# Hybrid decoder step: the first gate and up blocks as plain products behind the first layer norm

### Which function is being tuned?

```python
    mix = merge_heads(attn_o, hg_o, hg, hg_norm_g[l], w_out[l])
    x = layer_norm(ALPHA * x + mix, ln1_g[l], ln1_b[l])
    x = layer_norm(ALPHA * x + swiglu(x, w_gate[l], w_up[l], w_down[l]), ln2_g[l], ln2_b[l])

def swiglu(h, wg, wu, wd):
    return (jax.nn.silu(h @ wg) * (h @ wu)) @ wd
```

### Which lines change?

- The first pair of blocks (q = 0, gate, and q = 1, up) is no longer done by 7 products each. PE computes them as plain products, over 16 feature tiles, 2 x 128 columns and 2 token halves, three passes each, in eight PSUM banks. The tiles go in natural order. For feature tile k PE waits for the tile's rest, does the gate's 12 matmuls and, after every odd tile, 12 of the up block; the second half of the up block follows the last tile.
- The two weight blocks are loaded and split during the last four tiles of the output projection, in buffers of their own (`first`, `fh`, `fl`) that lie over the attention output and the weight buffers.
- DVE subtracts the mean in the first norm, one tile ahead of its scaling; POOL keeps its part in the second norm. `xh` and `xl` are made for all 520 columns of each tile.
- The token differences, splits and sums for the block that now comes first in the list (q = 2) wait for PE's counts (`GATE_0`, `UP_LEFT`, `UP_0`), because their buffers lie over those of the first pair. DVE multiplies the first pair straight from PSUM after ACT's SiLU. `ORDER` has 294 entries.
- SP loads the first pair early, block 2 after the last early split, and block 3 after `UP_LEFT` and `UP_0`. The normed tiles are stored in four pieces of four tiles.

```diff
-NP_ = 7 * NQ
+Q0 = 2
+NP_ = 7 * (NQ - Q0)
...
-LOW = places(split_order([("w", 0), ("w", 1), ("xt", 6), ("w", 2), ("xt", 5), ("xt", 7), ("xt", 4)]), S_E)
+LOW = places(split_order([("w", 0), ("xt", 6), ("w", 1), ("w", 2), ("xt", 5), ("w", 3), ("xt", 7), ("w", 4), ("w", 5), ("xt", 4)]), S_E)
...
+GATE_0, UP_LEFT, UP_0 = T_E + 1, T_E + 2, T_E + 3
...
+    first = [at("first0", [P, KD, 2 * P], F32, O_ATT), at("first1", [P, KD, 2 * P], F32, O_RAW)]
+    fh = [at(f"fh{q}", [P, KD, 2 * P], F32R, o) for q, o in enumerate((O_ATT + 2 * HB, O_WH))]
+    fl = [at(f"fl{q}", [P, KD, 2 * P], F32R, o) for q, o in enumerate((O_ATT + 2 * HB + 16384, O_WL))]
...
-        for q in range(NQ):
+        sp.wait_ge(sem("att_in"), NH)
+        sp.dma_start(first[0][:, :, :], wg3[:, :, 0:2 * P]).then_inc(sem("pair_b0"), 16)
+        sp.wait_ge(sem("l_split"), S_E - 1)
+        sp.dma_start(first[1][:, KH:KD, :], wu3[:, KH:KD, 0:2 * P]).then_inc(sem("pair_b1"), 16)
+        sp.wait_ge(sem("l_split"), S_E)
+        sp.dma_start(first[1][:, 0:KH, :], wu3[:, 0:KH, 0:2 * P]).then_inc(sem("w_in1"), 16)
+        for q in range(Q0, NQ):
...
+            if q == 2:
+                sp.wait_ge(sem("l_split"), LOW["c", 1, 0])
+            if q == 3:
+                for c in range(0, KD, 4):
+                    sp.wait_ge(sem("x1_full"), c + 4)
...
+                sp.wait_ge(sem("mm"), UP_LEFT)
...
                 for e in range(2):
-                    stat_square(2 * i + e + 4 * n2, 0)
+                    m = 2 * i + e + 4 * n2
+                    stat_square(m, 0)
+                    if m == 12:
+                        act.wait_ge(sem("pair_b0"), 16)
+                        first_high(0, 0)
+                    if m == 13:
+                        first_high(0, 1)
+                        act.wait_ge(sem("pair_b1"), 16)
+                        act.wait_ge(sem("mm"), T_D2 + 14)
+                        first_high(1, 1)
+        act.wait_ge(sem("w_in1"), count_w(1))
+        act.wait_ge(sem("mm"), T_E)
+        first_high(1, 0)
...
+        high(0)
+        token_high(5)
+        token_high(6)
+        high(1)
+        token_high(7)
+        act.wait_ge(sem("mm"), GATE_0)
+        act.wait_ge(sem("x1_kept"), 64)
+        act.wait_ge(sem("formed"), FORMED["t", 4])
+        for m, h in FIRST_AT:
+            act.activation(gbuf[:, 0, m, h * LIVE:h * LIVE + LIVE], first_bank(0, m, h), ACT.Silu).then_inc(sem("act_took"), 1)
+        token_high(4)
...
+        def first_pair(q, k):
+
+            for m in range(2):
+                for h in range(2):
+                    cols = (LO, HI)[h]
+                    ins = passes(first_bank(q, m, h), fh[q][:, k, P * m:P * m + P], fl[q][:, k, P * m:P * m + P],
+                                 xh[:, k, cols], xl[:, k, cols], k == 0, k == KD - 1)
+            return ins
+
         pe.wait_ge(sem("ln_moments"), 2)
+        for k in range(KD):
+            pe.wait_ge(sem("l_split"), LOW["x1", k])
+            ins = first_pair(0, k)
+            if k == KD - 1:
+                ins.then_inc(sem("mm"), 1)
+            if k % 2 == 1:
+                ins = first_pair(1, k // 2)
+        ins.then_inc(sem("mm"), 1)
+        for k in range(KH, KD):
+            ins = first_pair(1, k)
+        ins.then_inc(sem("mm"), 1)
...
+                    if m >= 12:
+                        first_low(*((0, 0), (0, 1), (1, 1), (1, 0))[m - 12])
...
+        def center(i):
+
+            if i >= 4:
+                dve.wait_ge(sem("x1_full"), i - 3)
+            V.tensor_tensor(lnd1[:, i % 4, S0:NT], sacc[:, i, S0:NT], mu1[:, S0:NT], ALU.subtract).then_inc(sem("centered"), 1)
...
+        center(0)
         for i in range(KD):
-            scaled(0, i)
+            if i + 1 < KD:
+                center(i + 1)
+            scale(i)
             if i >= 1:
                 x1_low(i - 1)
         x1_low(KD - 1)
```

More of the change, by code:

```diff
@@ L82, in split_order @@
 def split_order(weights):
-    order = [("x1", i) for i in range(KD)] + weights + [("w", n) for n in range(3, NP_)]
+    order = [("c", 0, 0), ("c", 0, 1), ("c", 1, 1), ("c", 1, 0)]
+    order += [("x1", i) for i in range(KD)] + weights
+    order += [("w", n) for n in range(len([e for e in weights if e[0] == "w"]), NP_)]
     order += [("hid", k) for k in range(5)] + [("down", 0)] + [("hid", k) for k in range(5, CK)]
@@ L93, in took_order @@
 def took_order():
-    act, dve = [], []
+    act, dve = [("c", j) for j in range(4)], []
     for n in range(NP_ + 2):
@@ L450, in program, with first_bank, count_w, hidden_of @@
     LO, HI = slice(S0, S0 + LIVE), slice(S0 + LIVE, NT)
-    LN_ORDER = [k // 2 + KH * (k % 2) for k in range(KD)]
+    FIRST_K = (slice(0, KH), slice(KH, KD))
+    FIRST_AT = ((0, 0), (1, 0), (0, 1), (1, 1))
+    def first_bank(q, m, h):
+        return (((acc[:, 0, q], acc[:, 1, q]), ((b4, b5)[q], (b6, b7)[q]))[m][h])[:, 0:LIVE]
+    def count_w(q):
+        return FROM_W[q % 2] + 16 * (q // 2 + q % 2)
+    def hidden_of(p):
+        return 4 + 3 * p
     def block_of(q, i):
@@ L744, in _ @@
                         .then_inc(sem(f"{name}{b % 2}"), 16)
[L746 to L758, removed]
+        pool.wait_ge(sem("ln_moments"), 3)
+        for i in range(KD):
+            if i % 4 == 3:
+                continue
+            if i >= 4:
+                pool.wait_ge(sem("y_ready"), i - 3)
+            nc.gpsimd.tensor_tensor(lnd2[:, i % 4, S0:NT], sacc[:, i, S0:NT], mu2[:, S0:NT], ALU.subtract).then_inc(sem("centered"), 1)
         pool.wait_ge(sem("k_out"), 48 * NG)
@@ L1162, in _, with first_high @@
             act.activation(xh[:, k, S0:NT], attn_o[:, k, S0:NT], ACT.Copy).then_inc(sem("att_h"), 1)
+        def first_high(q, j):
+            act.activation(fh[q][:, FIRST_K[j], :], first[q][:, FIRST_K[j], :], ACT.Copy).then_inc(sem("h_split"), 1)
         for n2 in range(4):
@@ L1185, in high @@
                 act.wait_ge(sem("formed"), FORMED["w", q, i])
+            if n == 1:
+                act.wait_ge(sem("mm"), UP_LEFT)
+            if n == 2:
+                act.wait_ge(sem("mm"), UP_0)
             if n >= 3:
@@ L1190, in _, with token_high @@
         scale_of(1)
[L1191 to L1197, removed]
-            act.activation(xh[:, k, cols], sacc[:, k, cols], ACT.Copy).then_inc(sem("h_split"), 1)
-        nc.scalar.preload_act_table_set("silu_and_others")
-        high(0)
-        high(1)
-        for e in (6, 5, 7, 4):
+        def token_high(e):
             act.wait_ge(sem("formed"), FORMED["t", e])
@@ L2227, in finish_square, with first_low @@
                 .then_inc(sem("q_sum"), 1)
+        def first_low(q, j):
+            dve.wait_ge(sem("h_split"), HIGH["c", q, j])
+            V.tensor_tensor(fl[q][:, FIRST_K[j], :], first[q][:, FIRST_K[j], :], fr(fh[q][:, FIRST_K[j], :]), ALU.subtract)\
+                .then_inc(sem("l_split"), 1)
         ch(V.memset(ssum1[:], 0.0))
@@ L2445, in _ @@
             if k < KD:
-                scaled(1, k)
+                scaled_2(k)
             for u in y_after(k):
```

160 lines of the change are left out of this document (88 added, 72 removed).

### What does the profiler show before the change?

How to read it: one execution, slowest core, us unless ns; L and a number is a source line. 1 busy time by engine, 2 the same in 40 slices (tenths; PEclk the granted TensorE clock), 3 DMA queues, 4 the chain that set the end, 5 groups by cost and what they waited for, 6 DMA issues and landing times.

```text
span 2696.0 us, 47639 instructions
## 1 busy us (share of the span) xinstructions
PE 2556.8 (95%) x20475; PEld 2492.9 (92%) x20475; DVE 1597.5 (59%) x2228; ACT 980.5 (36%) x1566; POOL 195.9 (7%) x214
## 2 busy tenths in 40 slices
PE   5999999999999999946999999999999799999996
PEld 5989999999998888946999999999999799999995
DVE  5257677776657521668777777777777533333345
ACT  5244333442333421334444444444444322212223
POOL 1111111121000121030000000000000000000002
PEclk9899999999999888977999999999999899999998
DMA  4313233333222322213333333333333553333221
GB/s 135 107 48 95 79 94 88 86 94 92 75 72 71 94 87 71 79 48 126 126 117 111 126 120 108 126 123 106 126 125 105 170 176 109 118 114 120 87 66 64
DMA packets 289983, 275.28 MB, mean 102 GB/s; under 512 B 8201, under 2 KB 266553, under 8 KB 289273
## 3 DMA queue, kind: packets, MB, share of 16 engines
q1 hardware_dynamic: 282464, 250.92, 29.8%
q0 software_dynamic: 7344, 21.80, 2.6%
HBM read 245.41 MB, written 27.29 MB: 101 GB/s over the span
## 4 chain that ended last, share of the span: by engine, by line
PE 51%; DVE 1%; DMA 0%; ACT 0%; issue 0%; DVEq 0%; ACTq 0%
PE acc L1726 47%; PE b L1726 5%; DVE lnd L2270 0%; DMA stg<-hid_dram 0%; DVE lnd L2265 0%; DVE dl L2404 0%; ACT sacc L1292 0%; DVE hl L2399 0%; ACT dh L1270 0%; DVE ytok L2451 0%; PE b L1310 0%; ACT ytok L1298 0%; PE b L1717 0%; PE b L1715 0%; PE acc L1310 0%
## 5 line engine op out<-in xcount | busy, mean ns | idle before, releaser
L1326 PE MATMUL acc<-xh,wh 128*128 128x260 f32 (+2 forms) x2144 | 460.2, 297 | 9.2 <-DVE xl L2166 3.8
L1326 PE MATMUL acc<-xl,wh 128*128 128x260 f32 (+2 forms) x2144 | 442.2, 288 | 0.0
L1326 PE MATMUL acc<-xh,wl 128*128 128x260 f32 (+2 forms) x2144 | 441.4, 288 | 0.0
L1188 ACT ACTIVATE ph<-pair 128x1024 fp32r<-128x1024 f32 x264 | 279.9, 1061 | 437.3 <-PE acc L1726 433.4
L2283 DVE TENSOR_TENSOR pl<-pair,ph 128x1024 fp32r<-128x1024 f32 x264 | 323.4, 1225 | 170.4 <-ACT ph L1188 170.4
L1726 PE MATMUL acc<-hh,dh 128*128 128x260 f32 x1408 | 399.6, 284 | 13.7 <-DVE dl L2404 11.2
L1726 PE MATMUL acc<-hl,dh 128*128 128x260 f32 x1408 | 399.5, 284 | 0.0
L1726 PE MATMUL acc<-hh,dl 128*128 128x260 f32 x1408 | 399.2, 284 | 0.0
L1326 PEld LDWEIGHTS acc<-xh,wh 128*128 128x128 f32 (+1 forms) x2144 | 338.2, 193 | 16.4 <-DVE xl L2166 5.0
L1726 PE MATMUL acc<-xh,ph 128*128 128x260 f32 x1056 | 300.4, 284 | 42.6 <-DVE pl L2283 42.6
L1326 PEld LDWEIGHTS acc<-xl,wh 128*128 128x128 f32 (+1 forms) x2144 | 339.6, 193 | 0.0
(11 more groups left out here) (422 smaller groups left out, 4362.1 us busy)
## 6 DMA issues: line engine op xcount, KB each, us to landing
raw<-in_w_in_dram SPq DMA_DIRECT2D x52, 1024.0 KB, 5.5
pair<-in_w_gate_dram SPq DMA_DIRECT2D x44, 1024.0 KB, 5.8
pair<-in_w_up_dram SPq DMA_DIRECT2D x44, 1024.0 KB, 5.0
draw<-in_w_down_dram SPq DMA_DIRECT2D x32, 1408.0 KB, 6.5
raw<-in_w_out_dram SPq DMA_DIRECT2D x16, 1024.0 KB, 5.6
hid_dram<-hid SPq DMA_DIRECT2D x22, 520.0 KB, 3.2
stg<-hid_dram SPq DMA_DIRECT2D x44, 260.0 KB, 6.5
sacc<-x_dram SPq DMA_DIRECT2D x4, 1040.0 KB, 8.8
```

What stands on the lines that cost most here:

```text
L1188: act.activation(ph[n % 3][:, :, :], block_of(q, i), ACT.Copy).then_inc(sem("h_split"), 1)
L1326: ins = mm(acc[0:rows, t.odd, half, 0:n_], a, b[:, kx0 + k, lo + half * n_:lo + half * n_ + n_], start=(k == 0 and n == 0), stop=(k == kt ...
```

### How long did it take before?

| | |
|---|---|
| median of 3 runs | 2696.54 us |
| profiled execution, its own time | 2697.47 us |
| its span | 2696.0 us |
| mean granted TensorE clock | 0.964 |
| PE busy, share of the span | 2556.8 us, 95% |
| DVE | 1597.5 us, 59% |
| ACT | 980.5 us, 36% |
| POOL | 195.9 us, 7% |

### What did the forecast say?

PE was taken as the bound: what counts is how early it reaches its steady stretch and the products left. A gain of 11.2 + 11 x 2.88 = 42.9 us from the median's 2696.54 gave 2653.6; forecast 2654, range 2647 to 2663.

### Faster or slower?

The kernel now needs 1.6% less time.

The changed kernel takes 2656.54 us (median of 5 runs, 2640.65 to 2656.75) against 2696.54 us before (median of 5, 2690.87 to 2698.47). The ratio is 0.9837 with a 95% interval of 0.9819 to 0.9855. The forecast was 2654, with a range of 2647 to 2663.

What follows compares the result with a forecast made beforehand.

Steps and rivals of the forecast that it cites:

- The norm without GpSimd: First norm on DVE: at most 2.07 us a tile at 0.69 an instruction, last of 16 tiles ready by 1217.7.
- PE beside it: First pair: PE starts about 1186.75, loses 2.0 us at the lower clock, never waits for later tiles, ends at 1234.8.
- The bound for later tiles: First pair: its end moves only when the last tile comes after 1220.4, 2.25 us a tile.
- The early splits: Last four output projection tiles: four weight splits covered by DVE's idle time, the fourth with 0.7 us to spare.
- The handover: Start of the third block: PE waits for splits 3, 4 and 6, together 2.9 us, taken as 3.
- The rival of 10.7 us: Handover: DVE's longer queue costs PE up to 10.7 us and 2 us at the lower level, 2661 to 2664; chance 0.10.
- Takes the shift whole: Behind the gated products: down projection and second norm keep their order and pass on the whole gain.
- The sum: Whole kernel: 11.2 us plus 11 products of 2.88 us fewer, a gain of 42.9 us.
- The mean still at 1179.95: First norm: its mean on DVE should come at 1179.95 us, as before the change.
- The rival of the lower level: First pair: all 384 matmuls at 0.213 us, ending at 1268.5, 33.7 us later, time 2688; chance 0.03.

Runs made afterwards that it cites:

- E2: The changed kernel with the first norm's subtraction back on POOL; 2660.88 us, ratio 0.988.
- E3: The changed kernel with the four early weight splits put behind the last squares and sums of the output projection; 2661.69 us, ratio 0.9887.
- E8: The changed kernel with DVE's split 0 of the third block moved ahead of the wait for the gate's last matmul; 2655.39 us, ratio 0.9833.
- E5: The changed kernel with DVE's four gated products of the first pair moved from ahead of token rest 5 to behind split 4; 2654.81 us, ratio 0.9829.
- E1: The kernel before, with only the first norm's subtraction moved from POOL to DVE, one tile ahead; 2690.77 us, ratio 0.998.
- E9: The changed kernel with the normed tiles stored in the earlier kernel's pieces (2, 2, 4 and 8 tiles); 2656.37 us, ratio 0.9819.
- second comparison: The changed kernel run again, unaltered, against the kernel before; 2654.26 us against 2697.62, ratio 0.9832.
- E7: The changed kernel with one extra unused 128x2048 subtraction on DVE for each norm tile but the first; 2686.07 us, ratio 0.9951.
- E6: The changed kernel with one extra unused 128x520 subtraction on DVE for each norm tile; 2660.8 us, ratio 0.9841.
- E10: The changed kernel with the edits of E8 and E9 together; 2654.05 us, ratio 0.9841.

### Why was the prediction right, point by point?

The mechanism was right: PE follows the norm tile by tile, and 42.0 us of the 42.9 forecast are found. By its own steps:

- **The norm without GpSimd: right in what matters, the tile was over-counted.** The first plain product came at 6.84 us behind the mean (6.80 forecast). A tile took 1.83 us instead of up to 2.07, because consecutive instructions overlap: full durations (0.69) were added where starts (0.61 apart) count. The last tile was 4.2 us earlier than forecast, and the pair's end is where it was forecast all the same, since PE's own work ends the pair. That the price is POOL's was a choice between 0.69 and 1.77; E2 shows it.
- **PE beside it: right.** The pair ended at 54.76 and 55.74 us (54.85 forecast). No wait for a tile after the first is in the list of PE's waits. The clock rose at 1176.06, 10.9 us behind the mean, where the prediction said about 11. For the 21 matmuls at the lower level taken from the earlier trace rows the two profiles show 17 and 27, 1.6 and 2.5 us, inside the ends of 1.5 to 3. The bound for later tiles was too generous: in E2 the last tile came just at it (40.48 against 40.45 us), and the pair ended 2.2 to 3.2 us later instead of unmoved.
- **The early splits: right**, with a cover of 0.45 us in the first profile and 0.84 in the second, where 0.7 was forecast. E3 gives what it costs without it: 5.7 to 6.1 us.
- **The handover: right place, too large.** Forecast were 0.9 at split 3, 1.6 at split 4 and 0.4 at split 6, taken as 3 us; measured 0.52, 1.35 and none. E8 and E5 show that the queue behind DVE's wait for the gate's end sets it. The rival of 10.7 us did not come.
- **"Takes the shift whole": wrong by 1.1 to 1.5 us.** The stretch between the last gated product and PE's return behind the hidden tile's load is 1.1 to 1.5 us longer in every version with the change (23.7 to 24.2 against 22.6 to 22.7 in the kernel before and in E1). The load is issued behind the down weights and the reloaded tiles (8.78 us before, 10.04 after). E9 rules out the pieces of the stores. The traces point to the packet on the queue `instruction`: in all eleven profiles of versions with the change it starts 16.5 to 16.9 us behind the end of the products, while these loads are on their way, and in the kernel before and E1 at 25.4 us, when they have landed; its 1.1 us is about what the loads lose. No run moved the packet, so this cause is argued and not shown.
- **The sum.** 42.9 forecast; in the first profile +0.1 for the pair, +1.1 for the shorter handover, -0.6 in the steady run and -1.5 behind it give 42.0; in the second, -0.9 for the pair, +1.1, -0.6 and -0.4 give 42.1. That the sum is so near is in part luck, as these errors have opposite signs. The 0.6 is spread over the steady run, which took 2.3 us more than 294 x 2.88 after and 1.7 us more than 305 x 2.88 before; why was not sought. By the median the kernel gained 40.0 us, in the runs of the second comparison 43.4.
- **"The mean still at 1179.95": wrong for the profiled execution**, and for the second (1184.83). The execution forecast as 2654.6 on the scale of the profile before came out at 2640.65, because the stretch ahead of the change was 14.8 us shorter in it. The median over runs, not this profile, tests the forecast.
- **The rival of the lower level.** It needed PE to wait for each tile, and PE never did. E7 makes it wait, and the clock then goes up and down rather than staying low. The Trainium skill (TensorE: Matmul & The Clock Gate, section HAM oscillation) says of a loop that waits longer for each tile than it works on it that every tile starts at the lower clock. E7, with waits of up to 2.5 us, does so only in part: the tile at 1213.68 started at the lower level, the one at 1205.36 at the upper one, and fell in the middle of its work. No run here has waits as long as in that section's example.

### What carries over to other kernels?

Where an engine stands still because a later product needs all tiles of a norm, look for work that needs only one tile at a time, even if it takes more instructions: 48 more matmuls (5.8 us) bought 26.4 us of overlap. Cost it by the slower of the two sides per tile, and by the work that follows the last tile: up to that point a later tile costs PE little (in E2 the last tile came just there, 6.9 us later than in the changed kernel, and 2.2 to 3.2 us were paid), beyond it PE loses what the tile is late, and 0.6 to 3.1 us more (E6, E7). Such a change pays in full only if the operands of the overlapped work are prepared where others wait (here four splits, some 6 us otherwise), and its new waits stand where the same engine's queue starts again behind it.

### What had not been expected of the hardware

- The clock can fall while PE works: in E7 PE's wait ended at 1205.36 with the upper level still granted, the matmuls at 1207.03 ran at the lower one, and those at 1210.26 at the upper one again.
- How soon the upper level comes varies for identical work: in the changed kernel and in E3, E5 and E8 to E10, where PE waits for no tile after the first, 15 to 27 matmuls of the pair were at the lower level, a spread of 1.1 us.
- The granted clock of the stretch ahead of the change was 0.81 in one execution and 1.00 in another, over 50 us in which PE was busy throughout. The same code was moved by some 9 us in these 50 us and by 14.8 us in all, a third of the whole gain.
